# One of three modulation parts of a linear-attention mixer moves from VectorE's running sum to eight groups of matmuls on TensorE

## The chip, the core and the metric

The kernel runs on one core of a Trainium2 chip. The time of a run is device microseconds of that core. In the rows, PE is TensorE's matmul stream, PEld its weight loads, DVE is VectorE, ACT is ScalarE, POOL is GpSimd and SP is SyncE. POOL and SP do little arithmetic here; they mostly issue DMA transfers, each from a queue of its own, in program order.

## What is computed

Four layers run one after the other over 256 tokens of width 1024, in float32. Layers 0 and 1 have a windowed-attention mixer and a feed-forward part that gathers rows of a large table. Layers 2 and 3 have other mixers and sixteen experts each. Layer 2, whose mixer is the third of the four, is where the change is. Each layer has a modulation vector made from a condition vector and a 1024 x 6144 matrix. Layer 2 and 3, cut to what matters:

```python
cond = jax.nn.silu(c)
for i in range(DEPTH):
    sh1, sc1, g1, sh2, sc2, g2 = jnp.split(cond @ ada_w[i] + ada_b[i], 6, axis=-1)
    h = modulate(rmsnorm(x, norm_mix_g[i]), sh1, sc1)
    mix = gla_mixer(...) if i % N_MIXERS == 0 else lru_mixer(...)
    x = x + g1[:, None] * mix
    h = modulate(rmsnorm(x, norm_ffn_g[i]), sh2, sc2)
    x = x + g2[:, None] * grouped_moe(h, router_w, router_bias, moe_w_gate[i], moe_w_up[i], moe_w_down[i])
```

The third mixer projects h into queries, keys, values, gates and a decay, carries a 64-token-chunk state through the tokens, and projects the result back.

## The kernel before

There are no loops on the chip: each engine has one long program, written out by hand, and semaphores order the engines among each other. The order of the code of an engine is the order in which it works.

**The modulation.** A layer's 6144 modulation numbers are cut into three parts of 2048. A part is a sum over the 1024 entries of the condition vector, taken in eight pieces of 128. The matrix rows of a piece are 128 x 2048 floats, 1 MB. Pieces of a layer are numbered after one another, 24 to a layer, and the kernel needs part 0 of a layer while the layer before is still running: layer 2's mixer makes parts 1 and 2 of layer 2, and part 0 of layer 3. These are the 24 pieces 56 to 79.

All pieces from the ninth on come through `wide`, in a ring of six places (`ADA_RING`). POOL issues the loads in `ada_loads` (L640), and before each load it waits until the piece that had the place before has been read (`ada_free`).

**Two ways to make a part.** In most layers PE does it, in `ada_slots` (L855): for each piece four matmuls of a 32-column weight (one column of the condition vector, repeated) with 512 columns of the piece, each into its own 32 rows of a bank of `accs`. The fourth matmul frees the piece's place. In the third mixer DVE does it, in `add_piece` (L1751, L1754): it multiplies a piece by its 128 entries of the condition vector, one for each partition, and adds it to a running sum in `wide`; a tiny MEMSET behind each (L1756) frees the place. After eight pieces PE adds up the 128 partitions with four matmuls against ones (`sum_added`, L867). `added(l)` lists the parts that are made in this way.

**The order in the third mixer.** PE projects the queries (L772), the decay's small factors (L1079, L1086), keys and values; `sum_added` stands after the first and after the second half of the values, and after the gates for the third time. DVE has the first part's eight pieces, then the decay's arithmetic, then the second and third part's pieces. Behind the third sum ACT copies three rows of 128 x 512 from `accs` (`take_rows`, L1432), PE turns them into columns with twelve small transposing matmuls (`mod_cols`, L882), and DVE adds the bias (L1731). In PE's program the decay's cumulative sums (L1102) stand behind `mod_cols`, and the chunk states behind these (L1121, L1132): they wait for `mod_cols` by order, though not by data.

**What else hangs on the pieces.** POOL's loads of the expert weights (`expert_loads`, L666) wait until the last six pieces have been read and until all sums of the layer have been made. The first seven expert loads go into `wide` and are first read in the expert stage.

Of the kernel before, what the change touches and what calls it, by code (L numbers as in the profile page):

```python
# [20 lines left out]
KT = D // P  # L21
T = 256
TB = T // P
DEPTH = 2
# [170 lines left out]
def pieces(l):  # L195


    return ((l, 1), (l, 2)) + (((l + 1, 0),) if l + 1 < LAYERS else ())


def added(l):


    return ((l, 1), (l, 2), (l + 1, 0)) if l == DEPTH else ()


def sums_before(l):

    return sum(len(added(n)) for n in range(l))
# [142 lines left out]
def program(nc, x, w, side, experts, ada, small, first_const, gla_const, keys, rows, out):  # L352


    with ExitStack() as ctx:
# [182 lines left out]
        def ada_bank(l, part):  # L538

            return acc[3 if l == 1 and part == 0 else part]  # L540
# [215 lines left out]
        def _(pe):  # L756
# [52 lines left out]
            def token_slots(n, u, act, after=True, adas=0, fresh=()):  # L809

                for b in range(TB):
                    open_bank(u + b)
                for s in range(2):
                    mms = [(bank(u + b)[:, :], act[:, 4 * s + k, b * P:(b + 1) * P],
                            ring[:, (n + s) % RING, k * 512:(k + 1) * 512], s + k == 0, s == 1 and k == 3)
                           for b in range(TB) for k in range(4)]
                    slot_mms(n + s, mms, {3: unit_full[u % BANKS], 7: unit_full[(u + 1) % BANKS]} if s else {},
                             after or s > 0, fresh[4 * s:4 * s + 4])
                    ada_slots(adas)
# [21 lines left out]
            def ada_slots(n):  # L841


                todo = [i for i in range(ada_at[0], LAYERS * ADA_SLOTS) if not any(
                    (i // ADA_SLOTS, i % ADA_SLOTS // KT) in added(l) for l in range(LAYERS))][:n]
                ada_at[0] = todo[-1] + 1 if todo else ada_at[0]
                for i in todo:
                    l, part, k = i // ADA_SLOTS, i % ADA_SLOTS // KT, i % KT
                    if i < ADA_FIRST:
                        pe.wait_ge(first_landed[i], 16)  # L850
                    else:
                        later_i = i - ADA_FIRST
                        pe.wait_ge(ada_landed[later_i % ADA_RING], 16 * (later_i // ADA_RING + 1))
                    for g in range(4):
                        ins = mm(ada_bank(l, part)[32 * g:32 * g + 32, :],  # L855
                                 cact[:, l // DEPTH, k:k + 1].broadcast_to([P, 32]),
                                 ada_piece(i)[:, g * 512:(g + 1) * 512], start=k == 0, stop=k == KT - 1,
                                 skip_group_check=True)
                    ins.then_inc(ada_free(i), 1)

            def sum_added(l, j):


                which, part = added(l)[j]
                pe.wait_ge(ada_added, KT * (sums_before(l) + j + 1))
                for g in range(4):
                    ins = mm(ada_bank(which, part)[32 * g:32 * g + 32, :], one[:, 0:1].broadcast_to([P, 32]),  # L867
                             ada_sums[:, g * 512:(g + 1) * 512], start=True, stop=True, skip_group_check=True)
                ins.then_inc(ada_summed, 1)
# [3 lines left out]
            def mod_cols(u, at, which):  # L873


                l, part = which[-1]
                pe.wait_ge(ada_row, ADA_PARTS * l + part + 1)
                open_bank(u)
                for i in range(len(which)):
                    for c in range(4):  # L880
                        row = arena[:, at + i * 512 + c * P:at + i * 512 + (c + 1) * P]
                        ins = mm(bank(u)[:, 16 * i + 4 * c:16 * i + 4 * c + 4], row, ident[:, 0:P:32],  # L882
                                 start=True, stop=True)
                ins.then_inc(unit_full[u % BANKS], 1)
# [186 lines left out]
            def gla(l):  # L1071
# [20 lines left out]
                    sum_added(l, c)  # L1092
                for c in range(2):
                    token_slots(SLOT_OF["gg", l] + 2 * c, UNIT_OF["gg", l] + 2 * c, hT)
                sum_added(l, 2)
                mod_cols(UNIT_OF["mods", l], ROWS[l], pieces(l))
                la = room(L2["zz"], TB, 512)
                pe.wait_ge(la_ready, 1)
# [613 lines left out]
        def _(dve):  # L1712
# [26 lines left out]
            def add_piece(l, j, k):  # L1739


                which, part = added(l)[j]
                i = ADA_SLOTS * which + KT * part + k
                if k == 0 and j:
                    dve.wait_ge(ada_summed, sums_before(l) + j)
                n = i - ADA_FIRST
                dve.wait_ge(ada_landed[n % ADA_RING], 16 * (n // ADA_RING + 1))
                w = cact[:, which // DEPTH, k:k + 1]
                if k == 0:
                    dve.wait_ge(c_ready, 1)  # L1750
                    ts(ada_sums, ada_piece(i), w, None, ALU.mult).then_inc(ada_added, 1)  # L1751
                else:
                    dve.wait_ge(ada_added, KT * (sums_before(l) + j) + k)
                    stt(ada_sums, ada_piece(i), w, ada_sums, ALU.mult, ALU.add).then_inc(ada_added, 1)  # L1754
                dve.wait_ge(ada_added, KT * (sums_before(l) + j) + k + 1)
                v.memset(psr[:, k:k + 1], 0.0).then_inc(ada_free(i), 1)  # L1756
# [337 lines left out]
            def gla(l):  # L2094
# [12 lines left out]
                dve.wait_ge(soft_done, 1)  # L2107
                steps.sync()
                tt(zz, zz, e, ALU.subtract).then_inc(la_ready, 1)
                for j in (1, 2):  # L2110
                    for k in range(KT):
                        add_piece(l, j, k)

# [498 lines left out]
```

## Time and profile before

| | us |
|---|---|
| median of 3 runs (lowest to highest) | 2731.83 (2727.92 to 2735.03) |
| profiled execution, its time | 2729.68 |
| its span, first to last instruction | 2727.9 |
| PE busy in it | 2345.8 (86%) |
| DVE busy in it | 1231.8 (45%) |

The mean granted TensorE clock is 0.93 of full speed. PE's busy time is a mean over stages with different limits, so that what a change is worth has to be read in its own stage: which engine waits there for which, and what ends last. The trace gives that in three forms: the timeline (start, duration, engine, line, and in square brackets the idle time of the engine before the row and what ended it), the chain of work that ended last, and windows (busy time of each engine in a stretch, the granted clock as a share of full speed, and the DMA traffic).

### The profile page before, as it was taken

Reading aid. Unit: us, or ns where it says so; the run is one execution under the profiler, and the core shown is the slowest. Engines: PE = TensorE matmul, PEld = TensorE weight load, DVE = VectorE, ACT = ScalarE, POOL = GpSimd, SP = SyncE. Lnnn points to the kernel's source line nnn. Section 1 sums busy time; section 2 is a strip of 40 time slices with the busy share of each in tenths; the row PEclk is TensorE's granted clock in tenths of the full one; section 3 lists DMA queues with packets and bytes.
Section 4 is the critical chain, followed back from the end, with each engine's and each line's share of the span. In section 5 each row is a group of like instructions: output and inputs, shape, how many; then the busy total and the mean of one; then the engine's idle time right before and its main releaser. Section 6 shows DMA issues by size and latency. Waiting matters only on the chain.

```text
span 2727.9 us, 25829 instructions
## 1 busy us (share of the span) xinstructions
PE 2345.8 (86%) x9364; PEld 1228.0 (45%) x9364; DVE 1231.8 (45%) x2885; ACT 662.0 (24%) x1860; POOL 656.3 (24%) x831
## 2 busy tenths in 40 slices
PE   7999977777778999987887878997899989889997
PEld 3676433333333577443333333546443447644333
DVE  1337666776664226667667664554200022330002
ACT  1213323323233122322323233211111122211111
POOL 2104333333332103333333432110111110121111
PEclk9899988889899989999889999988999999889999
DMA  9839999999997757999999998882776874567797
GB/s 369 332 146 417 421 421 422 421 421 422 421 422 315 295 218 302 421 421 421 422 421 422 421 421 361 326 331 77 305 282 246 328 319 179 238 279 306 305 389 293
DMA packets 130126, 934.35 MB, mean 343 GB/s; under 512 B 14288, under 2 KB 16336, under 8 KB 16592
## 3 DMA queue, kind: packets, MB, share of 16 engines
q0 software_dynamic: 114768, 835.96, 74.3%
q1 hardware_dynamic: 15232, 96.75, 9.1%
q8 instruction: 74, 1.21, 0.2%
q14 instruction: 52, 0.43, 0.0%
HBM read 1070.02 MB, written 1.05 MB: 393 GB/s over the span
## 4 chain that ended last, share of the span: by engine, by line
PE 51%; DMA 28%; DVE 15%; ACT 4%; issue 2%; SPq 0%; POOL 0%; DVEq 0%; ACTq 0%; POOLq 0%
PE units L772 15%; PE units L1267 13%; DMA arena<-rows,idx 12%; DMA wide<-rows,idx 10%; PE accs L1026 10%; DMA wide<-experts 4%; DVE wide L2053 3%; DVE arena L2053 2%; PE units L1226 2%; PE accs L855 2%; PE units L787 2%; DMA arena<-experts 1%; ACT arena L1529 1%; PE accs L1320 1%; PE units L835 1%
## 5 line engine op out<-in xcount | busy, mean ns | idle before, releaser
L1026 PE MATMUL accs<-wide,arena 128*128 128x512 f32 x1040 | 514.7, 649 | 156.7 <-ACT arena L1529 154.7
L1026 PE MATMUL accs<-arena 128*128 128x512 f32 x1008 | 481.0, 631 | 80.5 <-ACT arena L1529 80.1
L1026 PEld LDWEIGHTS accs<-wide,arena 128*128 128x128 f32 x1040 | 209.2, 206 | 446.9 <-issue 248.5
L681 POOL DMA_INDIRECT wide<-rows,idx x260 | 244.7, 941 | 583.8 <-PE accs L1026 401.4
L1267 PE MATMUL units<-wide,arena 128*64 128x512 f32 x1536 | 345.6, 596 | 19.2 <-DMA wide<-experts 17.7
L1026 PEld LDWEIGHTS accs<-arena 128*128 128x128 f32 x1008 | 201.9, 203 | 351.3 <-issue 246.1
L681 POOL DMA_INDIRECT arena<-rows,idx x252 | 238.3, 945 | 374.9 <-PE accs L1026 349.5
L772 PE MATMUL units<-arena,ring 128*128 128x256 f32 (+1 forms) x1408 | 307.5, 382 | 14.8 <-ACT arena L1419 14.0
L772 PEld LDWEIGHTS units<-arena,ring 128*128 128x128 f32 x1408 | 266.5, 199 | 58.7 <-issue 23.4
L1392 ACT ACTIVATE arena<-units 128x512 f32<-128x512 f32 (+1 forms) x186 | 105.5, 574 | 694.2 <-PE units L772 246.3
L1517 ACT ACTIVATE wgt<-dots 128x4 f32<-128x4 f32 (+1 forms) x140 | 28.7, 205 | 856.2 <-DVE dots L2053 856.1
L666 POOL DMA_DIRECT2D wide<-experts x192 | 101.1, 528 | 551.5 <-PE units L1267 508.8
L1267 PEld LDWEIGHTS units<-wide,arena 128*64 128x64 f32 x1536 | 110.7, 137 | 227.0 <-issue 222.5
L2053 DVE CUSTOM_DVE_ANT_0 arena<-arena,units 128x1024 f32<-128x1024 f32 x126 | 152.3, 1219 | 124.0 <-DMA arena<-rows,idx 124.0
L2053 DVE CUSTOM_DVE_ANT_0 wide<-wide,accs 128x1024 f32<-128x1024 f32 x130 | 156.2, 1217 | 110.4 <-DMA wide<-rows,idx 110.1
L2053 DVE CUSTOM_DVE_ANT_0 wide<-wide,units 128x1024 f32<-128x1024 f32 x130 | 156.2, 1218 | 104.0 <-DMA wide<-rows,idx 104.0
L2053 DVE CUSTOM_DVE_ANT_0 arena<-arena,accs 128x1024 f32<-128x1024 f32 x126 | 150.8, 1217 | 90.7 <-DMA arena<-rows,idx 90.5
L2424 DVE SCALAR_TENSOR_TENSOR arena<-arena,wgt,units 128x512 f32<-128x512 f32 x22 | 16.4, 747 | 344.9 <-PE units L1267 344.9
L1529 ACT ACTIVATE arena<-ident,wgt 128x128 f32<-128x128 f32 x512 | 162.9, 386 | 1.5
L772 PE MATMUL units<-ring,arena 128*128 128x512 f32 (+1 forms) x352 | 146.4, 573 | 7.0 <-ACT arena L1419 6.8
L1267 PE MATMUL units<-arena 128*32 128x512 f32 x1008 | 132.6, 603 | 3.0 <-DMA arena<-experts 3.0
L2433 DVE TENSOR_TENSOR arena_r<-units,arena_r 128x512 fp32r<-128x512 f32 x44 | 30.4, 691 | 208.3 <-ACT arena_r L1693 208.3
(319 smaller groups left out, 2114.4 us busy)
## 6 DMA issues: line engine op xcount, KB each, us to landing
wide<-experts POOLq DMA_DIRECT2D x192, 1024.0 KB, 9.7
arena<-experts SPq DMA_DIRECT2D x126, 1024.0 KB
wide<-ada POOLq DMA_DIRECT2D x88, 1024.0 KB, 10.5
ring<-stream SPq DMA_DIRECT2D x64, 1024.0 KB
keys_sb<-experts SPq DMA_DIRECT2D x18, 1024.0 KB
wide<-ada SPq DMA_DIRECT2D x7, 1024.0 KB, 13.5
arena<-side SPq DMA_DIRECT2D x6, 1024.0 KB, 7.1
wide<-rows,idx POOLq DMA_INDIRECT x260
```

The source lines that it names most:

```text
L666: pool.dma_start(exp_slot(l, i), experts[l - DEPTH, expert, s]).then_inc(exp_landed[at], 16)
L681: pool.indirect_dma_start(row_slot(i), None, rows[l], bass.IndirectOffsetOnAxis(ap=idx[:, n, k:k + 1], axis=0)).then_inc(row_sem(i), 16)
L772: ins = mm(o, a, b, start=start, stop=stop, skip_group_check=True)
L787: ins = mm(bank(u)[:, j * T:(j + 1) * T], side_slot(h)[:, at:at + P], hT[:, k, :], start=k == 0, stop=k == KT - 1, skip_group_check=True)
L855: ins = mm(ada_bank(l, part)[32 * g:32 * g + 32, :], cact[:, l // DEPTH, k:k + 1].broadcast_to([P, 32]), ada_piece(i)[:, g * 512:(g + 1) * ...
L1026: ins = mm(o[:, half * 512:(half + 1) * 512], diag[:, i % (2 * GROUP), :], row_slot(PICKS * l + i)[:, D + half * 512:D + (half + 1) * 512] ...
L1226: ins = mm(bank(u)[:, j * T:(j + 1) * T], tok[:, b, k * P:(k + 1) * P], to[:, b, at:at + 2 * P], start=b + part == 0, stop=b + part == TB)
L1267: ins = mm(o[j * n:(j + 1) * n, :], act[:, j * n:(j + 1) * n], exp_slot(l, i)[:, c * 512:(c + 1) * 512], start=start, stop=stop, skip_grou ...
L1392: af(o, i, func, **kw).then_inc(unit_taken[u % BANKS], 1)
L1529: ins = af(diag[:, (i + k) % (2 * GROUP), :], ident[:, :], ACT.Copy, scale=s[:, k:k + 1])
L2053: v.tensor_tensor_reduce(out=row, in0=row, in1=h, scale=1.0, scalar=0.0, op0=ALU.mult, op1=ALU.add, accum_out=dots[:, TOPK * n + k:TOPK * ...
L2433: took(tt(o_lo[:, cut], bank(u)[:, :], o_hi[:, cut].bitcast(F32), ALU.subtract), u)
```

## The change

Part 0 of layer 3 is taken out of `added(2)`. DVE adds up the pieces of two parts only, and PE makes the third part with `ada_slots` in the place where `sum_added` stood for the third time, at the end of the gates' projections.

```diff
 def added(l):
-    return ((l, 1), (l, 2), (l + 1, 0)) if l == DEPTH else ()
+    return ((l, 1), (l, 2)) if l == DEPTH else ()
...
                 for c in range(2):
                     token_slots(SLOT_OF["gg", l] + 2 * c, UNIT_OF["gg", l] + 2 * c, hT)
-                sum_added(l, 2)
+                ada_slots(KT)
                 mod_cols(UNIT_OF["mods", l], ROWS[l], pieces(l))
...
-                for j in (1, 2):
+                for j in range(1, len(added(l))):
                     for k in range(KT):
                         add_piece(l, j, k)
```

On PE, at the end of the gates' projections (L772 into `units`), the program differs in one row. A row gives the line, the operation, written and read tiles, and the number of instructions.

```order
 L867 MATMUL accs<-wide,one 32x512 x4
 L772 MATMUL units<-ring,arena 128x512 x32
-L867 MATMUL accs<-wide,one 32x512 x4
+L855 MATMUL accs<-wide,cact 32x512 x32
 L882 MATMUL units<-ident,arena 128x4 x12
 L1102 MATMUL units<-arena,later 128x512 x2
```

Four matmuls have become 32, four for each of eight pieces; everything behind them on PE has kept its place. Each piece's first matmul waits for the load of that piece.

On DVE, behind the second part's last piece, the eight pieces of the third part have gone; these are the first of them, with the semaphores that they waited for (`ada_landed` 0 to 5 are the six places of the ring).

```order
 L1754 SCALAR_TENSOR_TENSOR wide<-wide,cact 128x2048 [waits ada_added,ada_landed3]
-L1756 MEMSET psr 128x1 [waits ada_added]
-L1751 TENSOR_SCALAR wide<-wide,cact 128x2048 [waits c_ready,ada_landed4,ada_summed]
-L1756 MEMSET psr 128x1 [waits ada_added]
-L1754 SCALAR_TENSOR_TENSOR wide<-wide,cact 128x2048 [waits ada_added,ada_landed5]
-L1756 MEMSET psr 128x1 [waits ada_added]
-L1754 SCALAR_TENSOR_TENSOR wide<-wide,cact 128x2048 [waits ada_added,ada_landed0]
```

Sixteen instructions less stand there, and the MEMSETs that freed the places of these eight pieces are among them: the places are freed by PE now.

On ACT, the copies of the three rows (L1432) stand where they stood, behind the last of the gates (L1392), but the third waits for something else.

```order
 L1392 ACTIVATE arena<-units 128x512 [waits unit_full1]
 L1392 ACTIVATE arena<-units 128x512 [waits unit_full2]
-L1432 ACTIVATE arena<-accs 128x512 [waits ada_summed] x3
+L1432 ACTIVATE arena<-accs 128x512 [waits ada_summed] x2
+L1432 ACTIVATE arena<-accs 128x512 [waits ada_read5]
 L1392 ACT_TABLE_LOAD
```

The third copy now waits until the eighth piece has been read (`ada_read5`). POOL's and SP's programs have the same rows as before.

## Rows read from the trace of the kernel before

**Rows 1.** The page: span, and busy time of each engine.

```profile
span 2727.9 us, 25829 instructions
...
PE 2345.8 (86%) x9364; PEld 1228.0 (45%) x9364; DVE 1231.8 (45%) x2885; ACT 662.0 (24%) x1860; POOL 656.3 (24%) x831
```

**Rows 2.** The chain that ended last, third mixer: start, duration, engine and line.

```profile
1787.29 29.64 PE units L772 x64
...
1819.07 2.84 PE units L882 x24
1821.91 3.50 PE units L1102 x4
...
1827.54 4.57 PE units L1121 x16
```

**Rows 3.** Timeline around the second and third sum of the third mixer.

```profile
1785.36 1.93 PE L867 MATMUL accs<-wide,one 128*32 128x512 f32 x8 [4.74 <-DVE wide L1754]
...
1791.53 0.53 POOL L640 DMA_DIRECT2D wide<-ada  x1 [1.94 <-DVE psr L1756]
...
1806.14 2.35 DVE L1754 SCALAR_TENSOR_TENSOR wide<-wide,cact 128x2048 f32<-128x2048 f32 x1 [2.15 <-DMA wide<-ada]
...
1816.84 1.06 PE L867 MATMUL accs<-wide,one 128*32 128x512 f32 x8
...
1817.44 1.57 ACT L1432 ACTIVATE arena<-accs 128x512 f32<-128x512 f32 x3
...
1818.52 3.64 POOL L666 DMA_DIRECT2D wide<-experts  x7 [26.46 <-PE accs L867]
```

**Rows 4.** Groups of DVE in 1786 to 1818 us: count, busy us, mean ns.

```profile
L1754 DVE SCALAR_TENSOR_TENSOR wide<-wide,cact 128x2048 f32<-128x2048 f32 x7 | 16.5, 2351 | 2.6 <-DMA wide<-ada 2.5
```

**Rows 5.** Timeline of the fourth mixer's pieces on PE, through the same ring.

```profile
2311.60 5.36 PE L855 MATMUL accs<-wide,cact 128*32 128x512 f32 x48
...
2312.99 0.53 POOL L640 DMA_DIRECT2D wide<-ada  x1 [18.21 <-PE accs L855]
...
2313.85 0.53 POOL L640 DMA_DIRECT2D wide<-ada  x1 [0.33 <-PE accs L855]
...
2318.03 1.06 PE L855 MATMUL accs<-wide,cact 128*32 128x512 f32 x8 [1.07 <-DMA wide<-ada]
...
2320.54 1.93 PE L855 MATMUL accs<-wide,cact 128*32 128x512 f32 x8 [1.45 <-DMA wide<-ada]
...
2335.47 1.06 PE L855 MATMUL accs<-wide,cact 128*32 128x512 f32 x8 [0.97 <-DMA wide<-ada]
2336.60 0.60 ACT L1432 ACTIVATE arena<-accs 128x512 f32<-128x512 f32 x1 [7.91 <-PE accs L855]
```

**Rows 6.** Windows: busy of each engine, then granted clock, DMA share, GB/s.

```profile
29.00:31.00 2.00, 1.38 (x7) 1.38 (x7) 0.00 (x0) 0.57 (x1) 2.00 (x5) 0.50 1.03 430
1816.00:1819.00 3.00, 1.91 (x11) 0.24 (x9) 1.32 (x1) 2.05 (x4) 0.48 (x1) 1.00 0.00 0
1822.00:1825.00 3.00, 3.00 (x4) 1.13 (x4) 0.62 (x5) 0.60 (x1) 0.16 (x1) 0.50 1.01 418
2317.00:2320.00 3.00, 1.06 (x8) 0.16 (x8) 0.00 (x0) 2.99 (x9) 1.25 (x3) 1.00 0.99 412
2320.50:2327.00 6.50, 5.34 (x24) 0.60 (x24) 5.69 (x3) 1.85 (x2) 0.53 (x1) 0.50 1.01 427
```

**Rows 7.** Timeline at the start: columns of the first modulation part.

```profile
29.62 1.87 PE L882 MATMUL units<-ident,arena 128*128 128x4 f32 x8 [0.72 <-ACT arena L1432]
```

**Rows 8.** Timeline of the third mixer's chunk states on PE.

```profile
1832.04 3.67 PE L1132 MATMUL accs<-arena 128*64 128x256 f32 x8
...
1837.56 1.94 PE L1132 MATMUL accs<-arena 128*64 128x256 f32 x8
```

**Rows 9.** Timeline of POOL in the third layer's expert stage.

```profile
1904.09 4.92 POOL L660 TENSOR_TENSOR arena_r<-arena,arena_r 128x512 fp32r<-128x512 f32 x4 [81.93 <-ACT arena L1392]
1926.62 1.11 POOL L666 DMA_DIRECT2D wide<-experts  x2 [17.61 <-PE units L1267]
```

## The prediction, made before the changed kernel ran

> **What bounds the kernel now.** I read the page first, then the chain of waits, then the timeline and the windows of the one stage that the change touches. The page gives a span of 2727.9 us with PE busy for 86% of it [rows 1]; the profiled execution took 2729.68 us, so 1.8 us lie around the span. The busy share says little about an edit in one place, so I went to the chain. In the third mixer it runs on PE through the gates' projections without a hole, 29.64 us from 1787.29, then through the column matmuls L882 (from 1819.07), the decay sums L1102 and the chunk states L1121 [rows 2]. Up to the end of L1102 nothing on this path is a transfer or DVE work; whatever is put on PE between the gates and L882 moves everything behind it.
>
> The reader should see how the third sum stands in the timeline [rows 3]. DVE starts the last of its eight pieces at 1806.14 and needs 2.35 us for it, so it is through by 1808.5. PE reaches the sum at 1816.84, with no wait in brackets: DVE has been ready for more than 8 us. The second sum is different: there PE stood idle for 4.74 us until DVE was done (start at 1785.36). That wait belongs to the second part, which stays on DVE, and DVE's work up to it is the same in both programs.
>
> **What is removed.** On DVE eight pieces go: seven multiply-and-add instructions of 2351 ns, 16.5 us together [rows 4], one cheaper first piece, and eight tiny MEMSETs. They ended 8.3 us before PE wanted them, and DVE's next work waits for ACT to take the gates. Their price on the path is nothing, and so is the gain. On PE the third sum goes: 1.06 us, from 1816.84 [rows 3].
>
> **What is added on PE.** Before has a stretch that does the same: in the fourth mixer PE works through pieces from the same ring, the first six lying there already [rows 5].
>
> 1. *The first six pieces.* Loads 72 to 77 will have landed: POOL issues them when DVE frees places of the second part, and that part had ended when its sum began, at 1785.36 [rows 3], over 30 us early. In the fourth mixer six pieces (48 rows of L855, two passes for each of 24 matmuls) took 5.36 us from 2311.60 [rows 5]. Here that is 1816.84 to 1822.2.
>
> 2. *The two reloads.* The ring has six places, and the part has eight pieces. In the kernel before POOL issued the last two loads as DVE freed places, the last at 1791.53 [rows 3], under PE's projections. Now these places are freed only by PE's own first two pieces, so both loads come out in the open. In the fourth mixer the load followed 1.39 us after the start of the first piece (2312.99 after 2311.60) and the next one 0.86 us later (2313.85); the seventh piece started at 2318.03, 5.04 us behind its load, and the eighth at 2320.54, 6.69 us behind its own [rows 5]. Carried over: loads at 1818.23 and 1819.09, the seventh piece at 1823.27, the eighth at 1825.78. The DMA engines were at 0 GB/s from 1816 to 1819 [rows 6], so nothing else is in the way, as in the fourth mixer. There, though, four loads were out together and here only two; the lower bound for the second is the 5.04 us of a load alone, which would put the eighth piece at 1824.13, 1.65 us earlier. I take 6.69, since the second load follows the first by less than a load takes in either place.
>
> The Trainium skill, "DMA: Bandwidth & Descriptors", section on the anatomy of one DMA, gives a transfer about 2.0 us of fixed cost plus its bytes at 436 GB/s; by that, two loads of 1.05 MB back to back would be there 6.8 us after the first issue, at 1825.0 (an estimate from that page), and the sum would be 0.7 us smaller. The trace's 5.04 us for one load is longer than the page's 4.4, so I stay with the rows.
>
> 3. *The end of the part.* The eighth piece takes 1.06 us at full clock; ACT's copy starts 1.13 us after the piece's start (2336.60 after 2335.47) and takes 0.60 us [rows 5]; PE's L882 follows 0.06 us behind ACT, as before (1817.44 plus 1.57 is 1819.01, L882 at 1819.07 [rows 2, 3]). So L882 starts at 1825.78 + 1.13 + 0.60 + 0.06 = 1827.57 instead of 1819.07: **8.5 us later**.
>
> 4. *The clock.* In the fourth mixer the granted clock was 1.0 (2.4 GHz) from 2317 to 2320, while PE worked for 1.06 us of 3, and 0.5 (1.2 GHz) from 2320.5 to 2327 [rows 6]; the eighth piece took 1.93 us instead of 1.06 [rows 5]. The same holes stand before the seventh and the eighth piece here. If the clock falls as early as there, the eighth piece costs 0.87 more. L882 then runs at half clock too: eight of its rows took 1.87 us at the start of the kernel [rows 7], at a clock of 0.5 [rows 6], so 24 take 5.6 instead of 2.84 [rows 2], 2.8 more. That makes 12.1 us. If the clock falls only behind L882, as it did before (L1102 took 3.50 us, at 0.5 [rows 2, 6]), none of this is paid. The two places of the trace are equally near, so I take the middle, **10.3 us**.
>
> The Trainium skill, "TensorE: Matmul & The Clock Gate", section "HAM oscillation — how this bites in real kernels", says that a stream of matmuls which waits for its next slice of data between bursts loses the full clock at each such wait; by that rule the 12.1 us are what to expect. The trace agrees for the eighth piece of the fourth mixer.
>
> 5. *What hangs behind.* POOL's expert loads wait for the last pieces; they would start some 10 us after 1818.52 [rows 3]. POOL's next work behind the first seven starts at 1904.09 after 81.93 us of idling, and the next expert loads wait for PE until 1926.62 [rows 9]. Ten microseconds of some 80 are hidden. SP's loads of the ring of projections are gated by PE and shift with it. Everything from L882 on depends on the chain, so I see no place where the delay is absorbed.
>
> The sum on the profiled execution's own time is 2729.68 + 10.3 = 2740.0. The median of the runs shown lies 2.15 higher, at 2731.83; for the median of the changed kernel I say **2742 us**.
>
> **The rivals.**
>
> *Not slower by anything that can be measured.* The clock could go the other way: six pieces in a row right before L882 could keep it at 1.0 through L1102 and the chunk states. L1102 would shrink from 3.50 to about half, 1.75, and the chunk states would run as they do later: eight rows of L1132 took 3.67 us and the next eight 1.94 [rows 8], 1.7 less. Together 3.5 us back, and with 8.5 to pay that is 5.0, or 2737. For it speaks that the clock was 1.0 at 1816 to 1819; against it, that the holes of the reloads come after the six pieces, and that the clock fell in the fourth mixer in just such holes. It decides when more than 2.1 of the 10.3 us are given back: 0.3% of the median, which is what a measurement of this kernel can tell from no change, is 8.2 us. A second load that lands in 5.04 us works the same way, with 1.65.
>
> *Much slower.* The reloads could take as long as the last load before: issued at 1791.53, awaited by DVE until 1806.14, 14.6 us [rows 3]. That would add 7.9, so 18 us and 2750. Against it: that load shared the engines with a queue of others, and at 1816 to 1819 they moved nothing [rows 6].
>
> *Faster.* That needs DVE's third part to be what PE waits for, so that freeing DVE ends a wait. The only wait of this kind is the 4.74 us before the second sum [rows 3], and it ends with work that isn't touched; even all of it would have to be doubled to beat 8.5 us.
>
> **How the numbers follow.** The forecast, 8.5 to 12.1 us more with 10.3 as its middle, has a chance of 0.72; the clock or a quick reload giving back enough, 0.19; late reloads, 0.07; faster, 0.02. The runs before scatter by 3.9 us below and 3.2 above their median, so the lower end of the forecast, 8.5, may be measured under 8.2: I move 0.10 of it to "within 0.3%". Slower is then 0.62 + 0.07 = 0.69, within 0.3% 0.29, faster 0.02. The range goes from just under the rival's 2737, 2736, to 12.1 on the median plus the scatter, some 2747, rounded up to 2748; the late reloads are left out.
>
> **What would show it.** PE in the profile after: no wait in front of six pieces of L855, about 5.4 us long, starting near 1816.8; then a wait for the DMA of about 1 us before the seventh and of 1 to 1.5 before the eighth; two POOL loads 1.4 and 2.3 us behind the start; L882 at 1827 to 1828.5, in 2.8 us or up to 5.6 by the clock; DVE idle where its eight pieces were; out-projection and expert stage shifted by one and the same amount. The forecast is wrong if PE passes the eighth piece before 1824, if the gates' projections get shorter without DVE's work beside them, or if the expert stage doesn't start later by what L882 does.

## The result, and the profile after

The changed kernel takes 2745.46 us (median of 9 runs, 2737.43 to 2753.17), the kernel before in the same comparison 2731.83. The ratio is 1.0059 with an interval of 1.0043 to 1.0075: slower by 16 us, with 12 to 20 as the interval's ends. The two medians lie 13.6 us apart. The prediction said 2742 in a range of 2736 to 2748, slower with a chance of 0.69. Direction and range held; the loss, 13.6 or 16 us, is some 3 to 6 us larger than its 10.3.

The profiled execution took 2750.31 us, 4.9 more than the median. The first lines are from the page, and answer to [rows 1]; the last counts a queue that becomes a topic below: its number of transfers, MB and share (74 and 1.21 MB before).

```profile
span 2748.5 us, 25917 instructions
...
PE 2357.7 (86%) x9420; PEld 1235.8 (45%) x9420; DVE 1212.5 (44%) x2869; ACT 662.2 (24%) x1860; POOL 656.7 (24%) x831
...
q8 instruction: 75, 1.23, 0.2%
```

Next the timeline around the change, which answers to [rows 3] and [rows 2]: start, duration, engine, line, tile, count, and in brackets the idle time before it and what ended it.

```profile
1788.30 1.93 PE L867 MATMUL accs<-wide,one 128*32 128x512 f32 x8 [4.74 <-DVE wide L1754]
...
1790.17 29.69 PE L772 MATMUL units<-ring,arena 128*128 128x512 f32 x64
...
1819.78 5.36 PE L855 MATMUL accs<-wide,cact 128*32 128x512 f32 x48
...
1821.18 0.53 POOL L640 DMA_DIRECT2D wide<-ada  x1 [31.98 <-PE accs L855]
...
1822.03 0.53 POOL L640 DMA_DIRECT2D wide<-ada  x1 [0.33 <-PE accs L855]
...
1826.28 1.06 PE L855 MATMUL accs<-wide,cact 128*32 128x512 f32 x8 [1.14 <-DMA wide<-ada]
...
1828.75 1.94 PE L855 MATMUL accs<-wide,cact 128*32 128x512 f32 x8 [1.41 <-DMA wide<-ada]
1830.75 0.60 ACT L1432 ACTIVATE arena<-accs 128x512 f32<-128x512 f32 x1 [9.29 <-PE accs L855]
...
1831.39 3.64 POOL L666 DMA_DIRECT2D wide<-experts  x7 [8.83 <-PE accs L855]
...
1831.40 5.29 PE L882 MATMUL units<-ident,arena 128*128 128x4 f32 x24 [0.72 <-ACT arena L1432]
...
1836.55 3.76 PE L1102 MATMUL units<-arena,later 128*128 128x512 f32 x4
...
1840.10 3.41 PE L1108 MATMUL units<-chunk_of,arena 128*128 128x2 f32 x16
...
1843.44 5.65 PE L1121 MATMUL units<-arena 64*128 64x256 f32 x16
...
```

In the same view the gates' projections of before are:

```profile
1787.22 29.69 PE L772 MATMUL units<-ring,arena 128*128 128x512 f32 x64
```

The reader should see three things. The gates' projections (L772, 29.69 us) end where the eight pieces of L855 begin, with DVE doing nothing beside them, and they are exactly as long as before. The two refills (the reloads of the prediction) that POOL issues at 1821.18 and 1822.03 hold the seventh and the eighth piece up for 1.14 and 1.41 us; I call such waits of PE holes. And from the eighth piece on everything runs at half speed: 1.94 us instead of 1.06, L882 in 5.29 instead of 2.84 [rows 2], L1108 in 3.41 and L1121 in 5.65 instead of 4.57.

The windows say why; the columns are those of [rows 6], the granted clock third from the end.

```profile
1825.00:1828.00 3.00, 1.20 (x12) 0.16 (x8) 0.00 (x0) 0.00 (x0) 0.00 (x0) 1.00 1.00 423
1828.00:1831.00 3.00, 1.94 (x8) 0.20 (x8) 0.00 (x0) 0.25 (x1) 0.00 (x0) 0.54 0.03 8
1831.00:1837.00 6.00, 5.60 (x25) 5.60 (x26) 0.27 (x3) 1.64 (x2) 3.64 (x7) 0.50 0.71 261
1837.00:1840.00 3.00, 3.00 (x4) 1.04 (x4) 0.40 (x3) 0.60 (x1) 0.00 (x0) 0.50 1.01 423
1840.00:1843.00 3.00, 3.00 (x16) 2.90 (x14) 1.23 (x1) 0.60 (x1) 0.00 (x0) 0.50 1.01 426
1843.00:1849.00 6.00, 6.00 (x19) 4.60 (x18) 2.25 (x4) 1.47 (x2) 0.00 (x0) 0.50 1.01 425
1849.00:1852.00 3.00, 3.00 (x8) 1.67 (x8) 0.87 (x2) 0.00 (x0) 0.00 (x0) 0.50 0.54 227
```

The clock was still 1.0 from 1825 to 1828, while PE worked for 1.20 of 3 us; it fell behind that, and stayed at 0.5 until 1852, over 20 us in which PE was busy nearly all the time.

To compare kernels I measure each profile from the start of its own first sum of the third mixer, the first use of L867, since PE was already 2.95 us later there than in the profile of before, ahead of anything that the change touches. In us, with the duration in brackets; the last column is the length of the fourth mixer, from the first matmul of its norm to that of the next:

| kernel | L882 | decay sums L1102 | L1108 | out-projection | expert stage | fourth mixer |
|---|---|---|---|---|---|---|
| before | 53.45 (2.84) | 56.15 (3.63) | (1.91) | 93.94 | 157.08 | 141.21 |
| changed | 62.83 (5.29) | 67.98 (3.76) | (3.41) | 107.77 | 170.83 | 144.90 |
| e1 | 59.45 (2.84) | 62.15 (2.62) | (3.41) | 100.97 | 164.13 | 144.88 |
| e2 | 62.02 (3.24) | 65.12 (3.76) | (3.41) | 105.19 | 169.28 | 144.66 |
| e3 | 48.69 (4.98) | 53.54 (3.76) | (3.41) | 93.53 | 156.69 | 141.59 |
| e4 | 51.38 (2.84) | 54.07 (1.96) | (1.84) | 90.19 | 153.43 | 144.85 |
| e5 | 52.27 (3.69) | 55.82 (3.76) | (3.41) | 95.47 | 158.46 | 145.09 |
| e6 | 62.62 (5.28) | 67.77 (3.76) | (3.41) | 107.47 | 170.49 | 141.58 |
| e7 | 74.45 (3.51) | 43.49 (1.88) | (1.84) | 82.74 | 147.15 | 144.56 |
| e8 | 51.38 (3.66) | 54.90 (3.76) | (3.41) | 94.57 | 157.58 | 141.45 |

Against before, the changed kernel has L882 9.38 us later, the out-projection 13.83 and the expert stage 13.75. The end is 17.65 us later, since the fourth mixer, which the change doesn't touch, takes 3.7 more. These with the 2.95 us ahead of the first sum are the 20.6 us between the two spans. Each row is one execution, and executions of one kernel differ: those of before in the last comparison lie between 2721.81 and 2741.91 us, and the profiled ones of e2 (2749.30 us) and e5 (2739.16) were the longest of their kernels.

### The profile page after: what moved, and what is told of

It is laid out like the page before. It is cut to its first block, busy times and chain, and to the rows that moved or that the text cites. A ratio compares the mean times of both kernels' runs of the same rounds, so it can differ in the third digit from the quotient of the medians.

```text
span 2748.5 us, 25917 instructions
## 1 busy us (share of the span) xinstructions
PE 2357.7 (86%) x9420; PEld 1235.8 (45%) x9420; DVE 1212.5 (44%) x2869; ACT 662.2 (24%) x1860; POOL 656.7 (24%) x831
## 3 DMA queue, kind: packets, MB, share of 16 engines
q8 instruction: 75, 1.23, 0.2%
## 4 chain that ended last, share of the span: by engine, by line
PE 52%; DMA 27%; DVE 15%; ACT 4%; issue 2%; SPq 0%; POOL 0%; DVEq 0%; POOLq 0%; ACTq 0%
PE units L772 16%; PE units L1267 13%; DMA arena<-rows,idx 13%; PE accs L1026 10%; DMA wide<-rows,idx 8%; DMA wide<-experts 4%; DVE wide L2053 3%; DVE arena L2053 2%; PE units L1226 2%; PE units L787 2%; PE accs L855 1%; DMA wide<-ada 1%; ACT arena L1529 1%; PE accs L1320 1%; PE units L835 1%
## 5 line engine op out<-in xcount | busy, mean ns | idle before, releaser
L772 PE MATMUL units<-arena,ring 128*128 128x256 f32 (+1 forms) x1408 | 308.1, 382 | 14.8 <-ACT arena L1419 14.0
L772 PEld LDWEIGHTS units<-arena,ring 128*128 128x128 f32 x1408 | 267.0, 199 | 58.8 <-issue 23.4
L1392 ACT ACTIVATE arena<-units 128x512 f32<-128x512 f32 (+1 forms) x186 | 105.5, 574 | 696.9 <-PE units L772 245.8
L772 PE MATMUL units<-ring,arena 128*128 128x512 f32 (+1 forms) x352 | 146.8, 575 | 6.8 <-ACT arena L1419 6.8
L640 POOL DMA_DIRECT2D wide<-ada x88 | 46.6, 535 | 345.7 <-PE accs L855 234.8
```

The lines of the kernel that those rows point to most:

```text
L640: pool.dma_start(ada_piece(i), ada[i]).then_inc(ada_landed[(i - ADA_FIRST) % ADA_RING], 16)
L772: ins = mm(o, a, b, start=start, stop=stop, skip_group_check=True)
L1392: af(o, i, func, **kw).then_inc(unit_taken[u % BANKS], 1)
```

## The experiments

Line numbers of a kernel with added lines lie up to a few dozen higher than those of before: the decay sums are L1102, L1105, L1106 or L1103.

**e1: the first two pieces half-way through the gates.** The changed kernel, with two pieces put between the halves of the gates' projections, so that the refills come under the second half.

```diff
                 for c in range(2):
                     token_slots(SLOT_OF["gg", l] + 2 * c, UNIT_OF["gg", l] + 2 * c, hT)
-                ada_slots(KT)
+                    ada_slots((2, KT - 2)[c])
```

> The changed kernel, but PE reads the first two of the part's eight pieces after the first half of the gates and the other six at the end, so that the two reloads run under the second half of the gates. Theory A (the price of the change is 5.8 us of PE work for eight pieces, less the old sum, plus the reloads in the open, plus a half clock that their holes bring): no wait for a DMA in front of any piece, L882 about 5.6 us later against the gates' start than before, in 2.8 us at full clock or little more; 5.5 to 8 us slower than before, about 2738 to 2740. Theory B (eight pieces of 32-column matmuls at this place cost what they cost wherever they are read, since they themselves bring the clock down): as the changed kernel, 13 us slower than before or more.

Measured: 2740.08 us against 2730.49 for before, ratio 1.0031 [1.0017, 1.0046], so 4.6 to 12.6 us slower: theory A's 5.5 to 8 lie in it, theory B's 13 or more don't. The timeline of e1:

```profile
1802.76 1.92 PE L855 MATMUL accs<-wide,cact 128*32 128x512 f32 x16
...
1804.15 0.53 POOL L640 DMA_DIRECT2D wide<-ada  x1 [18.34 <-PE accs L855]
...
1804.61 14.00 PE L772 MATMUL units<-ring,arena 128*128 128x512 f32 x32
1805.01 0.53 POOL L640 DMA_DIRECT2D wide<-ada  x1 [0.33 <-PE accs L855]
...
1818.54 5.36 PE L855 MATMUL accs<-wide,cact 128*32 128x512 f32 x48
...
1824.62 2.84 PE L882 MATMUL units<-ident,arena 128*128 128x4 f32 x24 [0.72 <-ACT arena L1432]
...
1827.32 2.62 PE L1102 MATMUL units<-arena,later 128*128 128x512 f32 x4
...
1829.73 3.41 PE L1108 MATMUL units<-chunk_of,arena 128*128 128x2 f32 x16
...
```

No piece waits for a transfer now, and the clock is full through L882. L882 is 6.0 us later than before and the out-projection 7.0, against 9.4 and 13.8 in the changed kernel. So in the profiles the exposed refills, with the clock that falls behind them, make about half of the changed kernel's loss in the third mixer; the other half is the bare length of eight pieces, 1.92 and 5.36 us, less the 1.06 of the sum that they replace, which makes 6.2.

**e2: the holes filled with work.** The changed kernel, with one more 128x512 matmul into a free bank in front of the seventh and of the eighth piece; nothing reads what they write.

```diff
-                ada_slots(KT)
+                for n, fill in ((6, 1), (1, 1), (1, 0)):
+                    ada_slots(n)
+                    for _ in range(fill):
+                        mm(acc[3][:, :], ident[:, :], hT[:, 0:2, :], start=True, stop=True, skip_group_check=True)
```

> The changed kernel with one more matmul of 128x512 in front of the seventh and one in front of the eighth piece, into a bank of accs that nothing reads before it is overwritten; it fills most of each hole and adds nothing to the result. Theory A (the holes bring the half clock, and the half clock costs some 5 us from the eighth piece to the chunk states): the granted clock stays at 1.0 up to L882, the eighth piece takes 1.06 instead of 1.94 us, L882 under 4 instead of 5.29; 3 to 5 us faster than the changed kernel, 8.5 to 10.5 slower than before. Theory B (the clock falls there anyway, or costs nothing): within 1 us of the changed kernel.

Measured: 2741.19, ratio 1.0044 [1.0027, 1.0060]. That is 4 us less than the changed kernel's loss, as theory A said, but the intervals of the two overlap, so the times alone don't decide it. The timeline of e2, the extra matmuls on L1098:

```profile
1822.62 1.13 PE L1098 MATMUL accs<-arena,ident 128*128 128x512 f32 x2
...
1823.77 1.06 PE L855 MATMUL accs<-wide,cact 128*32 128x512 f32 x8
...
1824.76 1.13 PE L1098 MATMUL accs<-arena,ident 128*128 128x512 f32 x2
...
1827.53 1.06 PE L855 MATMUL accs<-wide,cact 128*32 128x512 f32 x8 [1.64 <-DMA wide<-ada]
...
1829.31 3.24 PE L882 MATMUL units<-ident,arena 128*128 128x4 f32 x24 [0.72 <-ACT arena L1435]
...
1832.41 3.76 PE L1105 MATMUL units<-arena,later 128*128 128x512 f32 x4
...
```

PE still waits for the second refill, but the eighth piece takes 1.06 us and L882 3.24: 0.9 and 2.0 less than in the changed kernel, and these 2.9 us are what the fall of the clock in the holes costs in this pair of profiles. The other rows of the table bear it out. With two holes in front of it (changed and e6) L882 takes 5.29 and 5.28 us, behind one of 3.25 us (e3 below) 4.98; without a hole (before, e1, e4, e5, e8) it takes 2.84 to 3.69, and here, behind the one of 1.64 us that is left, 3.24. Behind L882 the work is as slow as there. The out-projection comes 2.6 us earlier; in this difference the pieces' start, 1.2 earlier against the first sum, and a second refill that was 1.2 slower (7.94 us from its issue to the piece, for 6.72; why, the trace doesn't show) cancel.

**e3: the second sum later, in the kernel before.** Is the 4.74 us wait in front of the second sum [rows 3] worth anything? The sum goes behind the first quarter of the gates; the third part stays on DVE.

```diff
                 for c in range(2):
                     token_slots(SLOT_OF["gv", l] + 2 * c, UNIT_OF["gv", l] + 2 * c, hT)
-                    sum_added(l, c)
+                    if c == 0:
+                        sum_added(l, 0)
                 for c in range(2):
-                    token_slots(SLOT_OF["gg", l] + 2 * c, UNIT_OF["gg", l] + 2 * c, hT)
+                    token_slots(SLOT_OF["gg", l] + 2 * c, UNIT_OF["gg", l] + 2 * c, hT,
+                                between=(lambda: sum_added(l, 1)) if c == 0 else None)
                 sum_added(l, 2)
```

> The kernel before, all three parts on DVE, but PE makes the second sum after the first quarter of the gates instead of in front of them, so that it doesn't wait 4.7 us for DVE. Theory A (that wait and the half clock behind it are the price of DVE's sums on the path; DVE's third part has 8 us in hand and is put off by only about 1 us): the 4.74 us wait goes, the gates run at full clock, some 2.5 us less; the third sum waits for DVE under 2 us; 4 to 7 us faster than before, about 2725 to 2728. Theory B (the third part is put off with the second sum and takes all of it back at the third sum): within 2 us of before.

Measured: 2730.54, ratio 1.0002 [0.9989, 1.0015]: between 3.0 us faster and 4.1 slower than before, so not theory A's 4 to 7 us faster, but theory B's no difference. The timeline of e3 (L869 is the sum, L884 the columns):

```profile
1786.83 1.06 PE L869 MATMUL accs<-wide,one 128*32 128x512 f32 x8
...
1805.51 2.35 DVE L1758 SCALAR_TENSOR_TENSOR wide<-wide,cact 128x2048 f32<-128x2048 f32 x1 [1.57 <-DMA wide<-ada]
...
1811.94 1.06 PE L869 MATMUL accs<-wide,one 128*32 128x512 f32 x8 [3.25 <-DVE wide L1758]
...
1813.72 4.98 PE L884 MATMUL units<-ident,arena 128*128 128x4 f32 x24 [0.72 <-ACT arena L1436]
...
```

The wait is gone at the second sum and comes back at the third. Against the first sum PE reaches it 7.6 us earlier than before, and DVE is through with its last piece 4.0 us later: its third part starts only when PE has taken the second sum, and its last pieces wait for their loads (1.57 us here). That is more than the 8.35 us that DVE had to spare, and PE stands for 3.25 us. L882 still begins 4.8 us earlier than before, but takes 4.98 us, and the out-projection gains 0.4.

**e4: both together.** The changed kernel, the second sum behind the first half of the gates with two pieces behind it, and the other six at the end.

```diff
                 for c in range(2):
                     token_slots(SLOT_OF["gg", l] + 2 * c, UNIT_OF["gg", l] + 2 * c, hT)
-                ada_slots(KT)
+                    if c == 0:
+                        sum_added(l, 1)
+                    ada_slots((2, KT - 2)[c])
```

> The changed kernel with both moves: the second sum behind the first half of the gates, where DVE has long been done, and two pieces read there, the other six at the end. Theory A: the wait of 4.74 us and the half clock behind it go (about 7 us), the pieces cost about 5.8 us without holes; 0 to 4 us faster than before, about 2728 to 2732, and 12 to 18 faster than the changed kernel. Theory B (PE work of eight pieces costs 13 us wherever it stands): 6 us slower than before.

Measured: 2731.81, ratio 0.9999 [0.9982, 1.0015]: as fast as before, some 16 us faster than the changed kernel, and clear of e1's interval. The timeline of e4:

```profile
1818.55 2.84 PE L882 MATMUL units<-ident,arena 128*128 128x4 f32 x24 [0.72 <-ACT arena L1435]
...
1821.24 1.96 PE L1105 MATMUL units<-arena,later 128*128 128x512 f32 x4
...
1823.05 1.84 PE L1111 MATMUL units<-chunk_of,arena 128*128 128x2 f32 x16
...
```

The third mixer is 3.75 us shorter than before at the out-projection: without a hole from the first piece on, PE keeps the full clock through L1108 in this execution (in e8 below it doesn't). So the changed kernel's loss can be undone by where the pieces and the second sum stand. In this profile the end of the span gives the 3.75 us back, by a fourth mixer of 144.85 us, as in the changed kernel, e1 and e2.

**e5 and e6: why the fourth mixer is longer.** In the profile of the changed kernel the timeline of the fourth mixer's pieces has, in place of the 2.5 us from piece to piece in [rows 5], one step of 3.77:

```profile
...
2337.39 1.94 PE L855 MATMUL accs<-wide,cact 128*32 128x512 f32 x8 [1.48 <-DMA wide<-ada]
2341.16 1.94 PE L855 MATMUL accs<-wide,cact 128*32 128x512 f32 x8 [1.84 <-DMA wide<-ada]
...
```

The view of transfers of that stretch names one more than before has there, from the queue of instructions:

```profile
...
q8 instruction: 1, 0.02, 0.2%
...
```

The changed kernel adds 56 matmul rows in the third mixer (9420 on its page, 9364 before [rows 1]), so the blocks in which PE's program is fetched end at other places of it. The Trainium skill, "Runtime: NRT & Kernel Launch", section "Instruction fetch mechanics", says that an engine's instructions come in blocks of 16 KiB, by transfers that its sequencer starts; the page of the profile agrees, with 1.23 MB in 75 transfers. For the next two runs both kernels got 28 one-column matmuls, 56 more rows, in PE's idle stretch before the out-projection; nothing reads their results.

```diff
                 o = room(L2["o"], TB, 1024)
-                pe.wait_ge(o_ready, 1)
                 u = UNIT_OF["oT", l]
+                open_bank(u)
+                for _ in range(28):
+                    mm(bank(u)[:, 0:1], ident[:, :], one[:, 0:1], start=True, stop=True, skip_group_check=True)
+                pe.wait_ge(o_ready, 1)
```

e5 is the kernel before with them, e6 the changed kernel with them.

> The kernel before with 28 one-column matmuls more on PE, as many as the change adds, in front of the third mixer's oT transposes, where PE idles for 10.7 us; they write a bank that the transposes overwrite. In the fourth mixer the profiles of the four kernels with the longer PE program show one instruction transfer more in the stretch in which PE waits for its late pieces, and are 3.5 us longer there. Theory C (the length of PE's program, not what the new instructions do, moves an instruction load into that stretch): the third mixer as before, within 1 us; the fourth mixer (from its norm's matmuls to the next norm's) 144.5 to 145 us instead of 141.2; 2 to 4 us slower than before in all. Theory D (the fourth mixer is longer because of what PE did in the third): 141.2 us, and no difference.

> The changed kernel with the same 28 one-column matmuls in PE's idle stretch, so that the instruction load of the fourth mixer moves on by as much again. Theory C: it leaves the stretch of the late pieces or comes under the first six, and the fourth mixer takes 141 to 142.5 us instead of 144.9; 2 to 4 us faster than the changed kernel. Theory D: 144.9 us as in the changed kernel.

Measured: e5 2730.13 against 2729.96 for before, ratio 1.0001 [0.9988, 1.0014]; e6 2743.99, ratio 1.0046 [1.0028, 1.0064]. Theory C's lengths of the fourth mixer came; its 2 to 4 us in e5's time didn't, nor a third mixer within 1 us of before (the out-projection is 1.5 later). The same timeline of e5, and then of e6:

```profile
...
2323.67 1.94 PE L855 MATMUL accs<-wide,cact 128*32 128x512 f32 x8 [1.47 <-DMA wide<-ada]
2327.39 1.94 PE L855 MATMUL accs<-wide,cact 128*32 128x512 f32 x8 [1.78 <-DMA wide<-ada]
...
```

```profile
...
2332.13 1.93 PE L855 MATMUL accs<-wide,cact 128*32 128x512 f32 x8 [1.40 <-DMA wide<-ada]
2334.62 1.93 PE L855 MATMUL accs<-wide,cact 128*32 128x512 f32 x8 [0.56 <-DMA wide<-ada]
...
```

In the profiles the padding turns it round: e5 has the step of 3.72 us and a fourth mixer of 145.09, e6 has 2.49 and 141.58. Over all ten profiles the fourth mixer takes 144.6 to 145.1 us where an instruction transfer falls among the loads of these pieces (changed, e1, e2, e4, e5, e7), and 141.2 to 141.6 where none does (before, e3, e6, e8).

The late load is only a part of that. In the changed kernel the step makes 1.3 of the 3.7 us. Most of the rest is PE's clock behind the pieces, as these rows of the changed kernel and then of before show:

```profile
...
2355.91 3.54 PE L882 MATMUL units<-ident,arena 128*128 128x4 f32 x16 [0.74 <-issue]
...
```

```profile
...
2337.70 1.95 PE L882 MATMUL units<-ident,arena 128*128 128x4 f32 x16 [1.17 <-DVE arena L2242]
...
```

The granted clock was 0.50 in the first and 1.00 in the second. From the start of L882 to the projection behind it the six long profiles need 3.4 us, the four short ones 1.8, and that projection takes 0.7 us more in the changed kernel than in before. Whether the late load brings the clock down there, no run separates.

The times don't confirm the loss: e5's interval leaves no room for more than 3.8 us, and 3.9 are what its profile, the longest of its twelve executions, shows in the fourth mixer alone; e6 is only 3.5 us below the changed kernel by the ratios, with overlapping intervals. How much of this the kernel pays when no profiler runs stays open.

e5 shows another thing. Up to the padding its program is that of before, yet its profile has L882 at 3.69 us, L1108 at 3.41 and L1121 at 5.65, and from the start of L882 to the out-projection it needs 43.2 us where before needed 40.5. The path from L882 on differs by 2.7 us between two executions of the same instructions.

**e8: e4 with the same padding.** The same lines as in e5, put into e4.

> The kernel with the second sum late and two pieces early, with the 28 one-column matmuls. Theory C: third mixer as in that kernel (3.7 us shorter than before), fourth mixer 141 to 142.5 instead of 144.9; 2 to 5 us faster than before. Theory D: no difference to that kernel, which was as fast as before.

Measured: 2728.07, ratio 0.9997 [0.9980, 1.0014], the same as before: theory C's 2 to 5 us didn't come. The fourth mixer is back at 141.45, but this time the clock fell during L882 (3.66 us), and the out-projection came 4.4 us later than in e4, though the instructions up to the padding are the same; why the clock fell in the one and not in the other, the traces don't show. In the profiles one gain hid the other; neither shows in the time.

**e7: the third part in PE's idle stretch.** The third part belongs to layer 3 and is first needed there. Of the numbers that L882 turns into columns the first to be needed are the mixer's gate, in part 1, for the out-projection's result. Yet L882, with all three parts, stood in front of the decay sums. In e7 DVE adds up two pieces of the third part, PE takes their sum and the other six pieces behind the chunk states, where it waits for DVE for over 10 us in every kernel above without the padding, and L882 follows there. The second sum stands behind the first half of the gates, as in e4. The edit is against the kernel before; ACT's copy of the third row and DVE's reading of the columns, which move along, are left out here.

```diff
-                sum_added(l, 2)
-                mod_cols(UNIT_OF["mods", l], ROWS[l], pieces(l))
...
                     outs(c)
+                pe.wait_ge(o_copied, 2)
+                pe.wait_ge(ada_added, KT * 2 + 2)
+                for g in range(4):
+                    mm(ada_bank(l + 1, 0)[32 * g:32 * g + 32, :], one[:, 0:1].broadcast_to([P, 32]),
+                       ada_sums[:, g * 512:(g + 1) * 512], start=True, stop=False, skip_group_check=True)
+                ada_at[0] = ADA_SLOTS * (l + 1) + 2
+                ada_slots(KT - 2)
+                mod_cols(UNIT_OF["mods", l], ROWS[l], pieces(l))
...
-                    for k in range(KT):
+                    for k in range(KT if j == 1 else 2):
                         add_piece(l, j, k)
```

> A version made from what the runs showed: the second sum behind the first half of the gates; of the third part DVE adds up two pieces (which frees the places for the reloads early), and PE adds their sum and the other six pieces in its idle stretch of 10.7 us behind the chunk states, after DVE has copied the states out of accs; the third row, L882 and the taking of the modulation move there too, so that the decay sums follow the gates directly. Theory A: the decay starts about 11 us earlier against the values than before (4.7 of the wait, 2 of the half clock, 5 of sum, rows and L882), and the late stretch hides 6.4 us of pieces, a row and L882 but for some 0 to 3 us; 6 to 12 us faster than before, about 2719 to 2725. Theory B (the work moved into the idle stretch comes out at its end, since 10.7 us were idle and 1.1 + 5.4 + 0.7 + 2.8 at full clock or 13 at half go in, and the instruction load costs 3.6): within 4 us of before.

Measured: 2722.41 (2717.88 to 2728.82) against 2729.96, ratio 0.9975 [0.9963, 0.9987], 7 us faster than before (3.5 to 10), where theory A said 6 to 12. The timeline of e7 (L1103 are the decay sums, L1147 the sum of the two pieces, L772 at the end the out-projection):

```profile
1807.06 1.88 PE L1103 MATMUL units<-arena,later 128*128 128x512 f32 x4
...
1831.09 1.06 PE L1147 MATMUL accs<-wide,one 128*32 128x512 f32 x8
...
1831.97 5.33 PE L855 MATMUL accs<-wide,cact 128*32 128x512 f32 x48
...
1838.02 3.51 PE L882 MATMUL units<-ident,arena 128*128 128x4 f32 x24 [0.72 <-ACT arena L1442]
...
1841.83 3.67 PE L825 MATMUL units<-ident,arena 128*128 128x128 f32 x16 [0.30 <-DVE arena L2179]
...
1846.31 29.82 PE L772 MATMUL units<-arena,ring 128*128 128x256 f32 x128 [0.81 <-DVE psr L2188]
...
```

The decay sums follow the gates at once and at full clock. Sum, pieces and L882 end just before DVE has the normed states ready: PE waits for 0.30 us at L825 instead of 10.7. The out-projection starts 11.2 us earlier than before and takes 29.82 us instead of 27.89; the fourth mixer takes 3.4 more in this profile. The 2.05 us by which this profile was ahead at the first sum already aren't counted in these. Three things move at once in e7: the second sum, L882, and the making of the third part. A kernel with L882 and the second sum moved and all three parts left to DVE was not run, so how much of the 7 us comes from each stays open.

## Why the prediction held, and where its size was off

*What is removed.* Held. DVE's eight pieces were worth nothing on the path: the gates took 29.69 us without them and with them. e3 adds the limit of that: with PE 7.6 us earlier and DVE 4.0 later, DVE is late.

*The first six pieces (1).* Held: 5.36 us, no wait in front, directly behind the gates.

*The reloads (2) and the end of the part (3).* Held to 0.1 us. The loads stood 1.40 and 2.25 us behind the start of the pieces (1.39 and 2.25 carried over), the seventh piece 6.50 (6.43), the eighth 8.97 (8.94). The bound by a load alone, 1.65 us less, didn't come true: two loads are as late as four. ACT's copy and L882 followed at the distances taken from [rows 5] and [rows 3], with the eighth piece at half clock.

*The clock (4): here the size is off.* The working had nothing to 3.6 us for it and took the middle, 1.8, and counted the stretch behind L882 as unchanged. Measured, the eighth piece cost 0.88 and L882 2.45, so 3.33: near the upper end. And behind L882 the changed kernel lost 2.0 more: L1102 took 0.13 longer, L1108 1.50 and L1121 1.08, of which shorter waits and rows gave 0.7 back. The out-projection comes 13.8 us later, not 10.3, and outside the 8.5 to 12.1 of the working. That the time lies in the range all the same is in part luck: 12.1 on the median of before would be 2743.9, 1.5 under the measured 2745.46, and only the 3.2 us of scatter added at the upper end cover it.

e2 shows that the holes are the cause of the first part, since filling them takes the 2.9 us away. For the part behind L882 the runs show something else. From the end of L882 to the out-projection the changed kernel needs 39.65 us and the profile of before 37.65; but without a hole e5 and e8 need 39.5 as well, e1 38.7 and e4 36.0, and e2, with one wait left, 39.9. So the 2.0 us are no more than what executions without a hole differ by, and the profile of before was on the short side. Against e5, with the instructions of before, the changed kernel needs 44.9 us from the start of L882 to the out-projection for 43.2, 1.7 more, where against before it is 4.5; e5's profile, though, is the longest of its executions.

The Trainium skill, "TensorE: Matmul & The Clock Gate", section "HAM oscillation — how this bites in real kernels", tells of a stream of matmuls that loses the full clock at each wait for its next slice of data; the waits of its example are some 3 to 5 us long, longer than the 1.14 and 1.41 us here, and the prediction set its 12.1 us beside them without that difference. The runs bear the 12.1 us out in the main: behind the two waits for data the clock was at 0.5, and where e2 put work into them, or e1 and e4 left none, the eighth piece and L882 kept the full clock or most of it. A single wait did not lower it at once: it was 1.0 at the seventh piece.

*What hangs behind (5).* Held in the third layer: out-projection and expert stage shifted by 13.83 and 13.75, and the expert stage started without a wait for POOL's loads, issued at 1831.39. Not foreseen was the 3.7 us longer fourth mixer, of which the working knew no cause. With it the profile's loss from the first sum on is 17.7 us, without it 14.0; the runs' 12 to 20 hold both.

*The rivals.* "Not slower" asked for a clock that the six pieces keep up, and got half of its picture in e1: without holes the clock was full through L882 (2.84) and most of L1102 (2.62), and the kernel was still 0.3% slower. "Much slower" fell, as no reload was late. "Faster" fell as argued for the changed kernel; e4 against e1 shows that taking the 4.74 us wait away does pay once the third part isn't on DVE, and e7 that with the part, L882 and the second sum placed anew the kernel can be faster than before.

## What to carry to other kernels

Work that moved from an idle engine to the one that bounds cost its bare length here, and to that came the refills of its ring, since the work itself had to free the places for its last loads, and the clock that fell in these holes. Let the first two reads stand earlier, so that the refills lie under other work (e1 and e4), or better, put the work where the bounding engine waits for another anyway and nothing reads its result yet (e7). A term for the clock is better taken from two executions of the same kernel than from one: here the same instructions from L882 on differed by 2.7 us between before and e5, and by 4.4 between e4 and e8.

## What the runs showed of the hardware that was not expected

- A PE that the profile shows as busy can have the half clock for long: from 1837 to 1849 it had no break in the changed kernel and ran at 0.5; L1102, L1108 and L1121 in this stretch are matmuls of 512, 2 and 256 columns. And the same place differs: in e8 L882 took 3.66 us right behind six pieces without a hole, in e4 2.84.
- One transfer of 16 KB from the queue of instructions stood beside a step from load to load of 3.77 us instead of 2.5, in the profiles; in all ten of them the length of the fourth mixer goes with such a transfer among its loads (144.6 or more, or 141.6 or less). Less than half of the difference is the late load, 1.3 of 3.7 us in the changed kernel; most of the rest is L882, 3.54 us at a clock of 0.50 instead of 1.95 at 1.00, and the start of the projection behind it.
